# Own key weights split on VectorE, transposes between two k steps, and an earlier fourth weight unit in a hybrid GLA and convolution block

**Profiler page.** How to read it: one execution, slowest core, us unless ns; L and a number is a source line. 1 busy time by engine, 2 the same in 40 slices (tenths; PEclk the granted TensorE clock), 3 DMA queues, 4 the chain that set the end, 5 groups by cost and what they waited for, 6 DMA issues and landing times.

```text
span 413.3 us, 7027 instructions; the slowest of 8 cores (411.2 to 413.3 us)
## 1 busy us (share of the span) xinstructions
PE 395.0 (96%) x2566; PEld 356.1 (86%) x2566; DVE 271.5 (66%) x529; ACT 256.5 (62%) x418; POOL 176.3 (43%) x146
## 2 busy tenths in 40 slices
PE   5899989799999999999999999999999999999993
PEld 5899978598889999988787999999999888888882
DVE  3827999878899989868466666776768322332324
ACT  3567887778988876389464667566566444433434
POOL 3595383377878888400002323322224233223324
PEclk9699999989999999999999999999999999999998
DMA  8973596244445521245933476646565566666522
GB/s 192 309 225 126 166 294 216 101 154 153 155 152 159 156 96 51 93 163 178 282 111 129 128 252 210 191 157 202 183 180 180 184 198 195 197 198 192 178 103 102
DMA packets 20188, 71.20 MB, mean 172 GB/s; under 512 B 2249, under 2 KB 2458, under 8 KB 20154
## 3 DMA queue, kind: packets, MB, share of 16 engines
q1 hardware_dynamic: 20154, 70.75, 54.1%
HBM read 69.69 MB, written 1.05 MB: 171 GB/s over the span
## 4 chain that ended last, share of the span: by engine, by line
PE 73%; DVE 12%; ACT 6%; DMA 3%; issue 3%; POOL 1%; SPq 0%; POOLq 0%; ACTq 0%; DVEq 0%
PE acc L113 22%; PE acc L115 22%; PE acc L114 22%; DVE w_lo L1032 2%; ACT w_hi L673 2%; DMA first_raw<-first 2%; DMA w_raw<-w_units 1%; DVE probs L1117 1%; PE acc L1832 1%; DVE qe L1082 1%; PE acc L1756 1%; PE acc L1755 1%; ACT xn_hi L718 1%; DVE ke L1102 1%; POOL w_lo L524 1%
## 5 line engine op out<-in xcount | busy, mean ns | idle before, releaser
L673 ACT ACTIVATE w_hi<-w_raw 128x1024 fp32r<-128x1024 f32 x94 | 99.0, 1058 | 84.7 <-PE acc L115 73.4
L1032 DVE TENSOR_TENSOR w_lo<-w_raw,w_hi 128x1024 fp32r<-128x1024 f32 x65 | 80.9, 1251 | 75.1 <-ACT w_hi L673 74.9
L524 POOL TENSOR_TENSOR w_lo<-w_raw,w_hi 128x1024 fp32r<-128x1024 f32 x29 | 71.8, 2476 | 132.7 <-ACT w_hi L673 132.7
L113 PE MATMUL acc<-hT_hi,w_hi 128*128 128x256 f32 x240 | 68.0, 283 | 0.0
L115 PE MATMUL acc<-hT_hi,w_lo 128*128 128x256 f32 x240 | 67.9, 283 | 0.0
L114 PE MATMUL acc<-hT_lo,w_hi 128*128 128x256 f32 x240 | 67.9, 283 | 0.0
L1020 DVE SCALAR_TENSOR_TENSOR acc<-u_sb,const_cols,acc 128x256 f32<-128x256 f32 x116 | 50.9, 481 | 0.0
L113 PE MATMUL acc<-w_hi,ff_hi 128*128 128x512 f32 x128 | 49.8, 389 | 0.0
L114 PE MATMUL acc<-w_lo,ff_hi 128*128 128x512 f32 x128 | 49.8, 389 | 0.0
L115 PE MATMUL acc<-w_hi,ff_lo 128*128 128x512 f32 x128 | 49.8, 389 | 0.0
L114 PEld LDWEIGHTS acc<-hT_lo,w_hi 128*128 128x128 f32 x240 | 46.1, 192 | 0.0
(11 more groups left out here) (260 smaller groups left out, 895.8 us busy)
## 6 DMA issues: line engine op xcount, KB each, us to landing
w_raw<-w_units SPq DMA_DIRECT2D x94, 512.0 KB, 4.5
xt_raw<-x_tr SPq DMA_DIRECT2D x14, 512.0 KB, 3.7
xn_raw<-x_nat SPq DMA_DIRECT2D x14, 512.0 KB, 3.6
first_raw<-first SPq DMA_DIRECT2D x2, 560.0 KB, 8.0
own_nat<-x_nat SPq DMA_DIRECT2D x2, 512.0 KB, 14.2
h_sb<-x_nat SPq DMA_DIRECT2D x2, 512.0 KB, 10.3
out<-hn SPq DMA_DIRECT2D x4, 256.0 KB, 2.3
first_raw<-first SPq DMA_DIRECT2D x3, 280.0 KB, 9.0
```

Of the source, the lines that this page charges most:

```text
L113: nc.tensor.matmul(out, w_hi, x_hi, start=first, stop=False)
L524: nc.gpsimd.tensor_tensor(w_lo[:, slot, :], w_raw[:, slot, :], w_hi[:, slot, :].bitcast(F32), ALU.subtract).then_inc(w_lo_ok[slot], 1)
L673: nc.scalar.activation(w_hi[:, slot, :], w_raw[:, slot, :], ACT.Copy).then_inc(w_hi_ok, 1)
L1032: nc.vector.tensor_tensor(w_lo[:, slot, :], w_raw[:, slot, :], w_hi[:, slot, :].bitcast(F32), ALU.subtract).then_inc(w_lo_ok[slot], 1)
```

**Old kernel.**

| what | value |
|---|---|
| median of 3 runs (lowest, highest) | 415.16 us (414.96, 415.6) |
| the profiled execution: time, span of its slowest core | 415.0 us, 413.3 us |
| spans of the 8 cores | 411.2 to 413.3 us |
| mean granted TensorE clock of the cores | 0.983 to 0.991 of full |
| busy share of the span: PE, DVE, ACT, POOL | 96%, 66%, 62%, 43% |
| waits of PE from 18 us to the end, longest | 1.5, 1.0, 0.8 and 0.6 us |
| the three diagonals of the own norm on ScalarE (L789) | begin at 26.59 us, 0.99 us in all |

**Task.**

```python
xn = rmsnorm(x, norm1_g)
proj = xn @ w_in            # q, k, v, g, z, conv in and conv gate
o_gla = rmsnorm(gla_chunked(q, k, v, log_a(z)), gla_norm_g) * silu(g)
o_conv = silu(group_norm(causal_depthwise_conv(c_in * sigmoid(c_gate))))
h = x + concat(o_gla, o_conv) @ w_out
h = h + square(relu(rmsnorm(h, norm2_g) @ w_mlp_in)) @ w_mlp_out
out = rmsnorm(h, final_norm_g)
```

**Patch.** The low parts of the own key weights move from GpSimd to VectorE for all six parts. The high parts of the last two parts (k = 6 and 7) move from VectorE to ScalarE. Twelve transposes of the identity go between k step 1 and k step 2. Weight unit 3, ("in", 0), is loaded ahead of the own natural tiles and rounded ahead of their squares.

```diff
-B_WARM, WARM_UPS = 1, 16
+KZ_ON_ACT = PARTS - 2
+B_WARM, WARM_UPS, WARM_BETWEEN = 1, 16, 12
 # sync
-            for u in range(RING):
+            for u in range(RING + 1):
                 load_unit(u)
             for t in range(TT):
                 sp.dma_start(own_nat[:, t, :], x_nat[NP + t]).then_inc(own_ld[t], 16)
             sp.dma_start(halo_nat[0:HALO, :], x_nat[NP - 1, P - HALO:P, :]).then_inc(own_ld[TT], 16)
-            for u in range(RING, RING + 2):
-                load_unit(u)
+            load_unit(RING + 1)
 # gpsimd
-            for i in range(PARTS - 1):
-                pool.wait_ge(okz_hi, i + 1)
-                c = part(i)
-                nc.gpsimd.tensor_tensor(own_kz_lo[:, c, :], kz_raw[:, c, :], own_kz_hi[:, c, :].bitcast(F32),
-                                        ALU.subtract).then_inc(okz_lo, 1)
 # scalar
             for k in range(KT):
                 act.wait_ge(first_ld[part_of(k)], 16)
+                if part_of(k) >= KZ_ON_ACT:
+                    nc.scalar.activation(own_kz_hi[:, k, :], kz_raw[:, k, :], ACT.Copy).then_inc(okz_last, 1)
                 nc.scalar.activation(xo_hi[:, k, :], xo_raw[:, k, :], ACT.Identity,
                                      scale=g1_first[:, k:k + 1]).then_inc(xo_hi_ok, 1)
...
             act.wait_ge(made, MADE_EARLY)
-            for t in range(TT):
+            w_high("in", 0)
+            for t in range(TT + 1):
                 own_square(t)
-            w_high("in", 0)
-            own_square(TT)
             w_high("gate", 1)
 # vector
                 dve.wait_ge(first_ld[i], 16)
-                nc.vector.tensor_copy(own_kz_hi[:, c, :], kz_raw[:, c, :]).then_inc(okz_hi, 1)
-                if i == PARTS - 1:
-                    dve.wait_ge(okz_hi, PARTS)
-                    nc.vector.tensor_tensor(own_kz_lo[:, c, :], kz_raw[:, c, :], own_kz_hi[:, c, :].bitcast(F32),
-                                            ALU.subtract).then_inc(okz_last, 1)
+                if i < KZ_ON_ACT:
+                    nc.vector.tensor_copy(own_kz_hi[:, c, :], kz_raw[:, c, :]).then_inc(okz_hi, 1)
+                    dve.wait_ge(okz_hi, i + 1)
+                else:
+                    dve.wait_ge(okz_last, PART_AT[i + 1] - PART_AT[KZ_ON_ACT])
+                nc.vector.tensor_tensor(own_kz_lo[:, c, :], kz_raw[:, c, :], own_kz_hi[:, c, :].bitcast(F32),
+                                        ALU.subtract).then_inc(okz_lo, 1)
 # tensor
             for k in range(KT):
-                if part_of(k) < PARTS - 1:
-                    pe.wait_ge(okz_lo, part_of(k) + 1)
-                else:
-                    pe.wait_ge(okz_last, 1)
+                if k == PART_AT[2]:
+                    for n in range(WARM_BETWEEN):
+                        nc.tensor.transpose(acc[:, B_WARM + 3 + n // 4, cols(n % 4)], ident[:, :], ident[:, :])
+                pe.wait_ge(okz_lo, part_of(k) + 1)
                 pe.wait_ge(xo_lo_ok, k + 1)
```

More of the change, by code:

```diff
@@ L288, in hybrid_block @@
         okz_hi = sem("okz_hi")
+        okz_last = sem("okz_last")
         okz_lo = sem("okz_lo")
-        okz_last = sem("okz_last")
         wk_hi_ok = sem("wk_hi_ok")
```

**Effect.** Slower: a run takes 0.72% more time than it did.

| | before | changed |
|---|---|---|
| median time | 415.1 us | 418.34 us |
| ratio to before, 95% interval | 1 | 1.0072 (1.0052 to 1.0093) |
| profiled execution: time; span of the slowest core | 415.0; 413.3 us | 420.02; 418.3 us |
| spans of the 8 cores | 411.2 to 413.3 us | 413.1 to 418.3 us |

The change made the kernel 0.72% slower. Disturbed executions are left out of all ratios here.

What follows compares the result with a forecast made beforehand. It took input preparation, then TensorE at half clock, to bound the start. K steps ending at 16.4 instead of 18.8 us gain 2.4 us, 2.1 carried: 415.16 - 2.1 = 413.0 us, range 411.9 to 414.9.

Steps and rivals of the forecast that it cites:

- The k steps: Eight steps of six matmuls for the own keys: transposes hold the clock up, steps end about 16.4 us, 2.4 us earlier.
- the last low part: VectorE's final xo_lo for the k steps: ready at 15.7 us, then six matmuls at full clock, 0.7 us.
- The price of a clock that falls: TensorE during the k steps: if the clock falls on even one core, only about 0.4 us of gain is left.
- The natural tiles: Own-token tiles behind unit 3's load: land perhaps 2 us later; diagonals done by 27.6 us, needed about 28.6, about fits.
- The half clock after the wait: TensorE after a stall at the diagonals: the forecast gave no size for a clock falling there.
- The way to a slower kernel that was named: Late natural tiles stall TensorE at the diagonals by 3 us or more: about 416.1 us; slower had chance 0.07.
- Carrying the gain to the end: From the k steps through q units, diagonals and later stages to the end: 2.1 of 2.4 us survives.

**Why the prediction was wrong.**

The prediction was 413.0 us, and the kernel took 418.34 us, 0.72% more than before. The main cause of the loss is the early load of weight unit 3, which held up the natural tiles of the own tokens. With that order alone put back, the split and the transposes kept, the kernel takes what it took before (ratio 1.0007, 0.9990 to 1.0024), while the changed kernel beside it stood at 1.0079 (1.0055 to 1.0103).

**The k steps: the mechanism held, the sizes only in part.** The prediction had the transposes delay nothing and hold the clock up, the xo_lo operations fall to about half beside an idle GpSimd, and the steps end at 16.4 us instead of 18.8. Two of those operations took 0.94 us instead of 2.03, the clock stood at 1.00 instead of 0.50 from 12 to 14 us, and the steps ended at 15.4 us on the slowest core. Some of that was luck: the input of the third part came 0.7 us sooner in that execution, and in the mean over the cores the next stage, the first q unit, got its low part only 2.1 us sooner than before. The prediction let VectorE's data decide the end, with the last low part at 15.7 us (its terms add up to 15.6); that part stood at 14.2 us, and TensorE worked without a gap from 12.3 us to the end, so the last steps were its own. The Trainium skill, page "GPSIMD Engine Reference", section "1. Specifications", says that GpSimd shares its SBUF interfaces with VectorE, with contention where VectorE reads two SBUF inputs; this trace agrees, 1.01 against 0.47 us for one xo_lo. The operation of 0.51 us that the prediction took as one alone was not quite that, as a GpSimd subtraction began 0.16 us behind it; but the last one before, with no subtraction beside it, took 0.51 us too.

The price of a clock that falls was overrated. The prediction left 0.4 us of the gain if it fell on one core. With the order put back and the transposes left out, five of eight cores fell to 0.57 to 0.63 in the mean from 10 to 14 us and were back at 0.95 to 1.00 from 14 to 18 us. The k steps still ended at 16.1 us in the mean over all cores and at 17.1 us on the latest, against 17.8 and 18.8 us before. With the transposes one core fell, and the steps ended at 15.7 us in the mean.

**The natural tiles: this step failed.** The prediction let them land "perhaps 2 us later", had the diagonals done by 27.6 us and needed at 28.6, and called that a fit. It took the time by which they were done from the kernel before and never moved it by the 2 us that it granted itself. In the trace after, the squares of the two tiles began 3.6 and 4.5 us later than before, because SP waited for VectorE to free the ring buffer of unit 3 and issued the tiles at 16.97 us instead of 6.14, and the DMA ran nearly dry from 16 to 18 us (59 GB/s). Before, the diagonals had been done 3.4 us ahead of TensorE (27.6 against 31.0 us). Now they began 3.05 us later and TensorE was there 3.4 us sooner, so it stood for 3.0 us. The Trainium skill, page "DMA: Bandwidth & Descriptors", section "Anatomy of one DMA — SWDGE (gpsimd) path", says that a transfer's semaphore wait happens on the issuing sequencer before dispatch; the trace agrees, with one issue row of 13.14 us in front of the tiles. ScalarE's new order cost nothing by itself in this trace, though it was not run alone: after rounding unit 3 ScalarE still idled 2.08 us for the first tile.

**The half clock after the wait: left out of the sum.** The way to a slower kernel that was named was this very stall, 3 us or more, priced at 416.1 us; the clock that falls after it was not in the price. On the slowest core TensorE was at 0.50 from 31 to 37.4 us. The rstd matmul behind the wait still came 0.3 us earlier there than before (30.7 against 31.0 us), and the gate logits 2.8 us later (38.5 against 35.7): the stall ate the gain of the k steps, and the half clock made the loss. With twenty transposes put into the gap, so that no core fell there, the ratio went from 1.0079 to 1.0029, or 416.19 us beside 414.95 us before: for the stall without the half clock the price was near. Only some cores fell, but the slowest sets the time.

**Carrying the gain to the end: wrong too, and hidden behind the loss.** The prediction carried 2.1 of 2.4 us (415.16 less 2.1 is 413.1, where it wrote 413.0). With the order put back, the q unit's low part starts 2.2 us sooner than before (mean over the cores), the rstd matmuls 1.4 us, the gate logits 1.3 us, the first MLP up matmul 0.5 us, and the mean span ends 0.1 us sooner. Part of it goes into a wait for the low part of unit 3, which is then loaded behind the own tiles: 1.4 us on the slowest core and 0.7 in the mean over the cores, against none on the slowest core and 0.1 in the mean before. Part seems to go into the prefix stage: in the one profiled execution of each, five cores then spent 6.8 us at half clock between 75 and 90 us, one core before; the others spent 3.4 us. That the earlier start causes this was not tested, nor was an order that loads unit 3 early and still leaves the own tiles in front of it.

**What to carry to other kernels.**

A load that waits for a buffer holds up the loads behind it in the same issue queue, as the own tiles here, issued at 16.97 instead of 6.14 us: before one is moved forward, ask when its buffer comes free and whose data stand behind it. When a producer and a consumer both move, move both times in the sum; a gain of 3 us on one side and a delay of 3 us on the other meet in a wait. A wait of 2 to 3 us on TensorE is priced with the half clock that may follow (here some 2.1 of the 3.0 us lost), and for a kernel on eight cores by the unluckiest core.

**What the runs showed of the hardware.**

- Waits of the same length ended differently. Behind a wait of 2.2 us at the diagonals one core of the changed kernel kept a granted clock of 1.00 from 28 to 40 us, and in its other profiled execution a core had 0.72 in the mean behind a wait of 2.2 us; 2.5 us gave 1.00 on one core and 0.72 on another of the same execution.
- In one session, on chip 0, where the kernel before took 426.79 us instead of the 414.95 us of another session on chip 3, all cores of a die stood together at a granted clock of 0.81 over long stretches, between the two levels, as in this window of the changed kernel with the order of unit 3 put back:

```profile
22.00:26.00 4.00, 4.00 (x30) 4.00 (x29) 1.22 (x1) 3.47 (x6) 3.92 (x5) 0.81 0.80 272
```

  The Trainium skill, page "TensorE: Matmul & The Clock Gate", section "Seeing it yourself", has a current limit of 13/16 of the clock once three cores of a die run dense matmuls. The level agrees with 0.81. The condition does not: in the other session, and in the profiled executions of before and after, eight cores ran the same matmuls with no stretch at 0.81. Whether the chip or the time made the difference was not tested.
